# The experts' loop: who copies the upper unit's weights, and where the empty turns stand

**Profile.** One profiled execution on the slowest core, in us unless ns is written; L12 is line 12 of the kernel. 1 busy time (PEld: TensorE's weight loads), 2 busy tenths in 40 slices (PEclk: granted clock), 3 DMA queues, 4 the chain that ended last, 5 costly groups with the idle time before them and its releaser, 6 DMA issues. The chain is left out here.

```text
span 1920.7 us, 45681 instructions
## 1 busy us (share of the span) xinstructions
PE 1711.4 (89%) x17664; PEld 1125.0 (59%) x17665; DVE 1027.4 (53%) x2124; ACT 584.5 (30%) x1017; POOL 639.4 (33%) x871
## 2 busy tenths in 40 slices
PE   7989999989897999999999969998788888888967
PEld 2555655446575777777777759944545555555522
DVE  3768866646834554565565547746743232323228
ACT  2111122222022443444344332101234444444410
POOL 5517200000003443344544334323244444444420
PEclk9999999999988999999999989999889999999989
DMA  9133566656315231122221045720498999979256
GB/s 310 52 119 115 169 224 209 227 181 223 104 43 151 71 95 53 35 69 76 78 76 49 9 141 202 257 83 26 170 346 278 373 332 381 400 263 360 96 234 285
DMA packets 217444, 334.44 MB, mean 174 GB/s; under 512 B 32225, under 2 KB 150772, under 8 KB 213828
## 3 DMA queue, kind: packets, MB, share of 16 engines
q1 hardware_dynamic: 195886, 279.23, 42.1%
q0 software_dynamic: 18368, 42.63, 6.1%
q10 hardware_dynamic: 3030, 10.28, 1.4%
HBM read 276.44 MB, written 73.59 MB: 182 GB/s over the span
## 5 line engine op out<-in xcount | busy, mean ns | idle before, releaser
L2940 PE MATMUL ps_jg<-me_ring,me_xT 128*64 x1856 | 216.7, 387 | 48.1 <-ACT me_ring L2996 46.1
L2940 PEld LDWEIGHTS ps_jg<-me_ring,me_xT 128*64 128x64 f32 x1856 | 134.1, 139 | 115.8 <-issue 62.1
L460 PE MATMUL ps_s<-hT,w_in_sb 128*128 128x512 f32 x432 | 194.1, 603 | 0.0
L2883 POOL TENSOR_TENSOR me_scr<-me_scr 128x1 f32<-128x1 f32 x236 | 73.6, 312 | 204.1 <-DVE me_yb L3027 178.3
L1356 PE MATMUL ps_gs<-hT,gt_w 128*128 128x512 f32 x240 | 136.2, 650 | 3.2 <-PEq L84 3.2
L2996 ACT ACTIVATE me_ring<-me_ring 128x2048 f32 x59 | 112.8, 1912 | 78.7 <-issue 65.8
L460 PEld LDWEIGHTS ps_s<-hT,w_in_sb 128*128 128x128 f32 x432 | 81.4, 194 | 93.0 <-issue 92.2
L3021 DVE TENSOR_TENSOR me_yb<-me_yb,ps_jg 128x128 f32<-128x128 f32 x58 | 16.7, 288 | 201.5 <-ACT me_yb L2985 201.4
L2951 PE MATMUL ps_jd<-me_ring,me_yb 128*64 x464 | 111.5, 600 | 5.4 <-issue 5.4
L2100 POOL TENSOR_TENSOR rc_lj<-rc_l,rc_lev 128x256 f32<-128x256 f32 x100 | 78.7, 805 | 110.0 <-PE ps_c L1781 109.6
L3027 DVE COPY me_yb<-ps_jd 128x1024 f32<-128x1024 f32 x58 | 71.0, 1225 | 74.4 <-PE ps_jd L2951 74.4
(11 more groups left out here) (592 smaller groups left out, 3875.4 us busy)
## 6 DMA issues: line engine op xcount, KB each, us to landing
me_ring<-in_exp_w_gate SPq DMA_DIRECT2D x64, 512.0 KB, 5.8
me_ring<-in_exp_w_up SPq DMA_DIRECT2D x64, 512.0 KB, 7.1
me_ring<-in_exp_w_down SPq DMA_DIRECT2D x64, 512.0 KB, 7.6
w_ad_sb<-in_w_ada SPq DMA_DIRECT2D x32, 512.0 KB, 4.1
w_in_sb<-in_w_in SPq DMA_DIRECT2D x31, 512.0 KB, 4.1
gt_w<-in_w_in SPq DMA_DIRECT2D x24, 512.0 KB, 4.3
zr<-in_w_ada SPq DMA_DIRECT2D x4, 2048.0 KB, 8.9
me_ring<-yj_dram SPq DMA_DIRECT2D x4, 2048.0 KB, 27.3
```

The source lines that it names most:

```text
L460: mm(ps_s[:, b, :], w_in[:, r, k, :], hT[:, k, 0:TS], start=(k == 0), stop=(k == KT - 1))
L2883: G.tensor_tensor(scr[:, c:c + 1], scr[:, 2:3], scr[:, 2:3], ALU.add)
L2940: last = mm(ps_gu[h, 0:2 * P].rearrange("p (w f) -> p w f", w=2), xT[:, s % 2, k, h], w, start=(k == 0), stop=(k == KT - 1))
```

**Starting point.**

| | before |
|---|---|
| median of 3 runs | 1932.87 us (1931.35 to 1934.39) |
| the profiled execution | 1922.48 us, span 1920.7 us |
| turns done (VectorE copies, L3033) | 58, from 1403.7 to 1834.7 us |
| from the gate and up matmuls of one turn to those of the next, near 1610 us | 7.28 us |
| TensorE busy (matmul), 1500 to 1700 us | 43.28, 44.38, 44.22, 43.82 of each 50 us |
| DMA share, 1500 to 1700 us, by 50 us | 0.96, 0.95, 1.01, 0.98 |
| granted TensorE clock, 1385 to 1415 us and 1500 to 1700 us | 0.66 and 1.00 |
| gather of tokens, issue to landing, 1450 to 1800 us | 6.7 us median, 8.8 us longest |

**Computes.**

```python
def moe_ffn(h, p):
    x = h.reshape(-1, D_MODEL)
    ...
    _, eidx = lax.top_k(sel, TOP_K)          # 8 of 64 experts for each token
    ...
    hg = jnp.einsum('nd,edf->nef', x, p['exp_w_gate'])
    hu = jnp.einsum('nd,edf->nef', x, p['exp_w_up'])
    y = jnp.einsum('nef,efd->nd', jax.nn.silu(hg) * hu * gates[..., None].astype(hg.dtype), p['exp_w_down'])
    y_sh = (jax.nn.silu(x @ p['sh_w_gate']) * (x @ p['sh_w_up'])) @ p['sh_w_down']
    return (y + y_sh).reshape(shape)
```

**Modification.** VectorE copies the gate and up weights (2,048 elements in each partition) directly after its product, and reads the registers for it before the product. ScalarE copies the down weights (1,024 elements) after it has moved the hidden values. In the loop the skipped groups come first; the group's number is counted in a register of its own. TensorE has one group unrolled instead of two.

```diff
--- before.py
+++ after.py
@@ -2835,14 +2835,17 @@
 
             return eng.value_load(table[0:1, ds(c * P + n, 1)], min_val=c // 2, max_val=(RING - 1, RING - 1, E_N)[c])
 
-        def run(eng, group, more=0):
+        def run(eng, group, peeled=2, more=0):
 
             end = eng.value_load(m.last_group[0:1, 0:1], min_val=1, max_val=GROUPS - 1)
-            for i in range(2 + more):
+            at = eng.alloc_register()
+            eng.reg_mov(at, peeled + more)
+            for i in range(peeled + more):
                 group(i)
-            with eng.Fori(2 + more, GROUPS + more) as i:
-                with eng.If(i < end + (1 + more)):
-                    group(i)
+            with eng.Fori(peeled + more, GROUPS + more) as i:
+                with eng.If(i + end > GROUPS - 2 + peeled + more):
+                    group(eng.snap(at, min_val=peeled + more, max_val=GROUPS - 1 + more))
+                    eng.reg_alu(at, at, 1, ALU.add)
             return end
 
         with nc.Block() as block:
@@ -2909,7 +2912,7 @@
                             scatter(i - DEEP, s)
                 G.memset(scr[:], 0.0).then_inc(m.j_scr, 1)
                 pool.wait_ge(m.j_scr, 1)
-                end = run(pool, group, 1)
+                end = run(pool, group, more=1)
                 for s in range(JG):
                     scatter(end, s)
                 for s in range(JG):
@@ -2967,7 +2970,7 @@
                             down(i - 1, JG - 1, n - 1)
                         turn_hidden(n)
                 turn(0, 0, 0)
-                end = run(pe, group)
+                end = run(pe, group, peeled=1)
                 down(end, JG - 1, end * JG + (JG - 1))
 
             @block.scalar
@@ -2992,17 +2995,16 @@
                 def hold(n):
                     second = ring_slot(m, ds(of_pair(act, 1, n), 1))
                     act.wait_ge(m.j_ready, of_pair(act, 2, n))
-                    wait(act, m.j_up, n)
-                    nc.scalar.activation(held[:, 0:2], second[:, 0, 0:2], ACT.Identity).then_inc(m.j_held, 1)
+                    wait(act, m.j_dn, n)
+                    nc.scalar.activation(held[:, 2], second[:, 0, 2], ACT.Identity).then_inc(m.j_held_d, 1)
 
                 def group(i):
                     for s in range(JG):
                         n = i * JG + s
                         turned((s + 1) % 2, n + 1)
                         silu(n)
-                        hold(n + 1)
                         hidden(n)
-                hold(0)
+                        hold(n)
                 turned(0, 0)
                 for c in range(2):
                     act.dma_start(m.g2[:, c], m.mods_dram[c, GATE2 * D:(GATE2 + 1) * D].partition_broadcast(P)).then_inc(m.j_vec, 16)
@@ -3026,11 +3028,12 @@
                     wait(dve, y_out[b], i * 16)
                     V.tensor_copy(yb[:, b], ps_d[:]).then_inc(m.j_y, 1)
 
-                def hold(n):
-                    second = ring_slot(m, ds(of_pair(dve, 1, n), 1))
-                    dve.wait_ge(m.j_ready, of_pair(dve, 2, n))
-                    wait(dve, m.j_dn, n)
-                    V.tensor_copy(held[:, 2], second[:, 0, 2]).then_inc(m.j_held_d, 1)
+                def hold(n, of=None):
+                    slot, ready = of or (of_pair(dve, 1, n), of_pair(dve, 2, n))
+                    second = ring_slot(m, ds(slot, 1))
+                    dve.wait_ge(m.j_ready, ready)
+                    wait(dve, m.j_up, n)
+                    V.tensor_copy(held[:, 0:2], second[:, 0, 0:2]).then_inc(m.j_held, 1)
 
                 blink = Chain(dve, m.j_base)
 
@@ -3049,14 +3052,17 @@
 
                 def group(i):
                     for s in range(JG):
-                        mul(i * JG + s)
+                        n = i * JG + s
+                        of = of_pair(dve, 1, n + 1), of_pair(dve, 2, n + 1)
+                        mul(n)
+                        hold(n + 1, of)
                         if s:
                             rows(i, s - 1)
                         elif not (isinstance(i, int) and i == 0):
                             rows(i - 1, JG - 1)
-                        hold(i * JG + s)
                         if isinstance(i, int):
                             base(i * JG + s)
+                hold(0)
                 plink = Chain(dve, m.j_pick)
                 for t in range(NT):
                     last = V.tensor_tensor(pick[:, t], m.slot[:, t].unsqueeze(1).to_broadcast([P, TOPK, E_N]),
```

**After the run.** The edit saved 0.9% of the run time.

The changed kernel takes 1911.99 us (median of 7 runs, 1906.31 to 1920.07) against 1931.83 us of the kernel before (7 runs, 1929.88 to 1934.39): a ratio of 0.991, 95% interval 0.9889 to 0.9931, so 17 us less by the ratio and 20 us by the medians. The ratios in this text are those on record with their intervals and not quotients of two medians (that would be 0.990 here).

What follows compares the result with a forecast made beforehand. The prediction took ScalarE's gate and up copy as the bound, then TensorE itself once the copy moved. 23 us from the turns, minus 1 for empty turns and 4 for weights, gave 18 saved: 1915 us, range 1897 to 1930.

Steps and rivals of the forecast that it cites:

- The limit: Experts' loop: ScalarE's gate and up copy ends last and holds TensorE's matmuls, 46.1 us in 53 waits.
- The step that gave too much to the engine: Gate and up copy: on VectorE at most 1.4 us, directly after the product, done before the transposes end; TensorE becomes limit.
- 19 us for the steady turns: Experts' loop: about 0.43 us saved a turn, times 53 waits, 23 us, less about 4 us of weight waits.
- TensorE's own gap, 0.3 us a turn: Between TensorE's transposes and matmuls: 0.50 us seen, 0.3 us taken because the queue runs further ahead in the steady loop.
- The empty turns: Skipped groups put first: 7 us gained at the end; TensorE pays some 5, ScalarE about 3, partly hidden; roughly 1 lost.
- The weights, 4 us given back: Busy DMA queues: faster turns ask for weights sooner, so about 4 us of the gain returns as waits.
- The forecast of slower: Whole kernel: 0.50 us gap (12 us saved), 8 us weight waits, 15 us early stops against 7 gained: 1937 us; slower 0.10.

**Why the prediction was right, and where it was not.**

**The limit.** The forecast was 1915 us, 18 us saved; 1911.99 us came, 17 to 20 us saved. The main cause of the gain is that the register reads left the chain. Before, ScalarE's copy of the gate and up weights waited 1.12 us after the SiLU, in which the sequencer read the slot and the expert from the table (two reads of 0.28 us at the median; the rest I put down to the arithmetic and waits that belong to them), and TensorE's matmuls waited for that copy in nearly every turn, 46.1 us in all. The reads as the trace of before has them for ScalarE, 1500 to 1600 us (count: min/median/max ns):

```profile
L2836 ACTq TENSOR_LOAD <-spare x26: 275/282/1036, 1505.4 to 1595.2; - x26
```

With ScalarE keeping the 1.91 us copy and only reading its registers ahead of the SiLU the kernel took 1906.12 us, 0.9885 of before; with the copy on VectorE but its registers read after the product it took 1944.3 us in its one run, no gain at all. Turns 6 to 57 tell the same from the traces: 377.4 us with the copy on ScalarE and late reads, 356.0 us there with early reads, 383.5 us on VectorE with late reads and 355.1 us there with early ones. So the early reads carry the gain, and on ScalarE they needed no swap.

**The step that gave too much to the engine.** The prediction said that the change takes the copy off the chain because VectorE needs at most 1.4 us for it and follows the product directly. The duration held (1.23 us) and so did the conclusion, but the faster copy was not needed: a 1.90 us copy that follows the SiLU without a gap ended 0.76 us before the transposes did. The change had both in it, so the forecast could not tell them apart; only the runs with one of them did.

The Trainium skill's "VectorE: DVE Perf Modes", section "The perf-mode tier table (the rule you actually need)", gives 1227 ns for a float32 copy of 2,048 elements in SBUF. The trace agrees: the median of 59 copies is 1227 ns.

**The sum, and luck in it.** The forecast had 19 us for the steady turns, net of waits for weights, and 1 us lost on the empty turns. The stages show 22.3 us gained in turns 6 to 57 and 4.6 us lost around them, 17.7 us in all against 18. The two misses, 3.3 and 3.6 us, cancelled: that the total is so close is luck.

**TensorE's own gap, 0.3 us a turn.** The forecast left TensorE a gap of 0.3 us before the matmuls of each turn. The average was right by way of something else. There is no gap in one turn of a group and 0.60 us in the other, 15.7 us in 26 waits; the average is 0.30 us. I had taken it for a queue that runs a little ahead. It is the edge of TensorE's loop: without the condition in the body the gap fell to 0.28 us, and with a body twice as long it came at every fourth turn (of turns 8, 12, 16, 20 and 24, which had it with the short body, only turn 12 did, 0.26 us). Undisturbed turns take 6.80 us on average (6.47 and 7.13) in place of 7.28, 0.48 us less each; 0.43 had been forecast. Turns 6 to 57 saved 22.3 us, 0.44 us each, with the waits for weights taken off.

**The empty turns, "1 us lost net".** This term was mis-sized. I forecast 7 us won at the end against 8 paid at the start. Measured in the full change, the end won 4.3 us and turns 0 to 6 lost 8.9 us, 4.6 us lost; with the loops alone changed the stages lost 3.8 us and the kernel ran at 1.0048 of before. The end won less since 2.77 us of the freed 5.38 us became a wait for the down copy. The swap is not the cause: with the loops alone changed, and the down copy still VectorE's, the same matmuls waited 2.49 us for it. That copy had been hidden behind the empty turns, and the forecast saw nothing behind them. At the start TensorE stands for 5.54 us before the transposes of turn 3, and the clock fell: the granted clock was 0.50, the lower of its two levels, from 1425 to 1435 us, and turn 2's matmuls took 5.77 us, against 3.67 at the full clock. The low clock was not new there, as they had taken 5.36 us in the kernel before; the stop was. Two turns later it was VectorE that TensorE waited for, 2.33 us, and not ScalarE, for whose 3 us the forecast had room: VectorE skips its own groups there (timeline after):

```profile
1451.00 1.02 ACT L2981 ACTIVATE me_xT<-ps_jx 128x1024 f32<-128x1024 f32 x1 [2.41 <-issue]
...
1456.05 0.29 DVE L3023 TENSOR_TENSOR me_yb<-me_yb,ps_jg 128x128 f32<-128x128 f32 x1 [5.66 <-issue]
...
1456.39 0.33 PE L2960 MATMUL ps_jh<-ident,me_yb 128*128 128x128 f32 x1 [2.33 <-DVE me_yb L3023]
```

TensorE's branches show how its own stop goes (sequencer rows of the loop's condition, 1422 to 1434 us: count, duration in ns, first and last start):

```profile
L2845 PEldq ALU_OP  x7: 36/36/42, 1424.5 to 1429.1; - x7
L2845 PEldq COMPARE_BRANCH  x7: 214/214/223, 1424.7 to 1429.2; - x7
```

Seven skipped groups, 4.5 us from the first branch to the seventh, 0.75 us each, of which the branch itself is 0.21 us. The Trainium skill's "Advanced Engine Details and Errata", section "Control Flow Timing", puts a compare-and-branch at about 108 ns. The trace does not agree: that of the loop's condition takes 45 ns on ScalarE and 56 ns on VectorE at the median, and on TensorE 214 ns where a group is skipped and 211 ns where one is entered. The Trainium skill's "Runtime: NRT & Kernel Launch", section "Instruction fetch mechanics", says that a taken branch whose target is outside the fetched window stalls for a fetch. The traces do not bear that out as the cause of the remaining half microsecond: from 1424 to 1430 us, where TensorE skips seven groups, the two instruction queues moved one packet each, and in the kernel before, from 1830 to 1842 us, where its seven skips stand at the end, none. What that half microsecond is stays open.

**The weights, 4 us given back.** The forecast let faster turns wait for weights. Right in kind and about in size. In the full change turns 29 to 31 took 25.4 us where undisturbed ones take 20.1, 5.3 us lost, because the copy waited for weights (timeline after):

```profile
1620.98 0.29 DVE L3023 TENSOR_TENSOR me_yb<-me_yb,ps_jg 128x128 f32<-128x128 f32 x1 [4.42 <-ACT me_yb L2988]
...
1624.24 1.23 DVE L3036 COPY me_ring<-me_ring 128x2048 f32 x1 [2.97 <-SPq L2859]
...
1625.71 3.67 PE L2943 MATMUL ps_jg<-me_ring,me_xT 128*64 x32 [2.21 <-DVE me_ring L3036]
```

SPq L2859 is the queue that announces landed weights. Busy time and DMA share of 1600 to 1650 us in the same trace (PE, PEld, DVE, ACT, POOL, clock, DMA share, GB/s):

```profile
1600.00:1650.00 50.00, 43.64 (x315) 25.62 (x313) 18.68 (x21) 16.01 (x26) 19.73 (x52) 0.97 1.01 391
```

After the next wait of the kind (1.96 us) turn 30's matmuls took 5.30 us instead of 3.67, at a granted clock of 0.57 from 1634 to 1638 us. Every faster kernel gives time back here: the five that saved in the steady turns, this one among them, lose 5 to 10 us in turns 27 to 31 against their own undisturbed turns. In the kernel before the same turns took 7.26 to 7.74 us each and lost 0.6 us.

**The forecast of slower.** The way to 1937 us had TensorE keep a gap of 0.50 us in every turn, 8 us of waits for weights, and stops in the first turns that cost 15 us. The gap averaged 0.30 us, the weights took 5.3 us, and turns 0 to 6 lost 8.9 us, so they could not outweigh the 22.3. That one engine after another would be stopped was right: TensorE before the transposes of turn 3, VectorE two turns later.

**What to carry to other kernels.**

When an engine's copy is what the next stage waits for, look at the "issue" ahead of it before moving the copy: here 1.12 us of register reads weighed more than the choice of engine, and reading them ahead of the previous wait was a small edit. Skipped passes of a loop are not free on a busy engine (0.75 us each on TensorE here), and putting them first did not pay here: they stopped TensorE in the first turns, and at the end they had hidden a copy. I would expect it to pay where the engine is idle anyway, which no run here shows. After a change that frees the limiting chain, read the end and the DMA-bound stretch again: each gave back a part.

**What the runs showed of the hardware.**

- A read of one register from a table in SBUF took 282 ns on ScalarE and 306 ns on VectorE at the median of 1500 to 1600 us in the kernel before, and 354 ns, up to 947, on VectorE where the reads followed the product directly. Two of them and what belongs to them were 1.12 us on ScalarE and 1.36 to 1.99 us on VectorE between one operation and the next; ahead of the wait they left no gap before the copy.
- TensorE's loop edge showed as a gap of about 0.28 us, and of 0.52 to 0.60 us with a condition in the body.
- A skipped group took TensorE 0.75 us, with 0.21 us for the branch.
- A small GpSimd operation grew where it met VectorE's down copy in the kernel before: one that began at 1612.67 took 0.60 us and ended at 1613.27, just behind the copy of 1612.52 to 1613.21. Between 1450 and 1800 us 48 of them took over 0.5 us, one in each turn. After the change the longest of 199 was 202 ns, against 716 ns before; that the copy is the cause is read from these times, and no run isolates it:

```profile
L2883 POOL TENSOR_TENSOR me_scr<-me_scr x190: 182/198/716, 1449.8 to 1798.4; 128x1 f32<-128x1 f32 x190
```

```profile
L2886 POOL TENSOR_TENSOR me_scr<-me_scr x199: 182/193/202, 1450.5 to 1796.6; 128x1 f32<-128x1 f32 x199
```

The first of these rows is of the kernel before, the second of the kernel after; TensorE's waits from 1450 to 1800 us name GpSimd in neither.
